# A two-layer hybrid decoder trunk with a mixture of experts: joined compressed attention, a residual parked in memory, and a seventh set of expert buffers

## The edit

- `RING` goes from 6 to 7. The home of expert 3 (and of 10, 17, 24, 31) is now `X` itself. To free it, a new function `park` writes each chunk of `X` to `x_rows` in HBM as soon as that chunk's output projection has been added, and SP reads all of it back when the 32nd gate/up is done. VectorE waits for that before it adds y.
- Down weights 3 and 4 change places in the area; down 3 is asked for in `park`, and homes 3 to 6 in a new `load_second`, down 5 behind the routing tables. The area grows by 1008 columns.
- At a layer's end the two w_in parts are asked for one by one, with the residual's return between them.
- The keys of the compressed branch are laid out as two masked copies side by side, so that one product with all 128 channels gives two heads: 8 products of 64 columns into one bank. Scores are kept 32 apart, the 32nd being zero, so that four heads of a chunk are turned by one transpose: 4 instead of 16. The values are laid out four times along the partitions (the hidden layer is written four times by ScalarE, and `compress_out` multiplies all) and masked by head, so that one product of 256 columns gives a chunk's four heads: 4 instead of 16.
- Copies follow: one of 128x512 for the turned probabilities, two for the outputs.

```diff
-RING = 6
+RING = 7
-            out += [(("cp", "co")[k // 4], c) for c in range(NC)]
+            out += [("cp", 0)] if k == 2 else [("co", i) for i in range(2)]
...
-        wgu = [area(a, [2, KD, FF]) for a in (0, 6144, 25680, 31824, 39008, 17488)]
-        wdn = [area(a, [2, DIM]) for a in (4096, 10240, 29776, 35920, 13392, 15440)]
+        wgu = [area(a, [2, KD, FF]) for a in (0, 6144, 25680)] + [X[:, :, :].rearrange("p c (k f) -> p (c k f)", f=FF)
+                                                                  .rearrange("p (j k f) -> p j k f", j=2, f=FF)] + \
+            [area(a, [2, KD, FF]) for a in (31824, 40016, 17488)]
+        wdn = [area(a, [2, DIM]) for a in (4096, 10240, 29776, 13392, 35920, 37968, 15440)]
...
+                down(l, 4, 0, fixed(4), None)
+            def park(l):
+                for c in range(NC):
+                    for j in range(2):
+                        copied(sp, (l, "wo", c, j))
+                    sp.dma_start(x_rows[P * c:P * (c + 1), :], X[:, c, :]).then_inc(s["x_out"], 16)
                 down(l, 3, 1, fixed(3), None)
             def load_second(l):
-                ready(sp, (l, "wo", NC - 1, 1))
-                for e in (4, 5):
-                    gate_up(l, e, e % 2, fixed(e), None)
-                    down(l, e, e % 2, fixed(e), None)
-            def load_third(l):
+                sp.wait_ge(s["x_out"], 16 * NC * (l + 1))
+                gate_up(l, 3, 1, fixed(3), None)
                 sp.wait_ge(s["h2_out"], 16 * (l + 1))
-                gate_up(l, 3, 1, fixed(3), None)
+                gate_up(l, 4, 0, fixed(4), None)
+                gate_up(l, 5, 1, fixed(5), None)
+                gate_up(l, 6, 0, fixed(6), None)
+                down(l, 6, 0, fixed(6), None)
+                sp.wait_ge(s["route_ready"], l + 1)
+                down(l, 5, 1, fixed(5), None)
...
-                sp.wait_ge(m["y_full"], PEEL - 2)
+                sp.wait_ge(m["y_full"], PEEL - 4)
                 if l + 1 < LAYERS:
-                    for i in range(2):
-                        load_in(l + 1, i)
+                    load_in(l + 1, 0)
+                sp.wait_ge(m["gu_full"], PEEL)
+                sp.dma_start(X[:, :, :], x_rows.rearrange("(c p) n -> p c n", p=P)).then_inc(s["x_back"], 16)
+                sp.wait_ge(m["y_full"], PEEL)
+                if l + 1 < LAYERS:
+                    load_in(l + 1, 1)
...
-                for o in range(2):
-                    t = take(pe, (l, "cs", o))
-                    for c in range(NC):
-                        for i in range(2):
-                            n = (2 * c + i) * NCMP
-                            r = slice(HD * o, HD * (o + 1))
-                            last = pe.matmul(t[:, n:n + NCMP], QKT[r, 4 + i, c * P:(c + 1) * P], KcT[r, :],
-                                             start=True, stop=True)
-                    filled(last, (l, "cs", o))
+                t = take(pe, (l, "cs"))
+                for c in range(NC):
+                    for i in range(2):
+                        n = (2 * c + i) * 2 * CW32
+                        last = pe.matmul(t[:, n:n + 2 * CW32], QKT[:, 4 + i, c * P:(c + 1) * P],
+                                         KcT[:, :, :].rearrange("p o n -> p (o n)"), start=True, stop=True)
+                filled(last, (l, "cs"))
...
-                        for h in range(HEADS):
-                            last = pe.transpose(t[0:NCMP, h * P:(h + 1) * P], Sc[:, i * HEADS + h, :], ident)
+                        for c in range(NC):
+                            last = pe.transpose(t[:, c * P:(c + 1) * P],
+                                                ScP[:, HEADS * c:HEADS * (c + 1), :].rearrange("p h n -> p (h n)"), ident)
...
-                        copied(pe, (l, "cp", i))
-                        for h in range(HEADS):
-                            last = pe.matmul(t[:, h * HD:(h + 1) * HD], PcT[0:NCMP, i * HEADS + h, :], Vc[0:NCMP, :],
-                                             start=True, stop=True)
+                        copied(pe, (l, "cp", 0))
+                        for c in (2 * i, 2 * i + 1):
+                            last = pe.matmul(t[:, (c % 2) * GW:(c % 2 + 1) * GW], PcT[:, c * P:(c + 1) * P],
+                                             Vc[:, :, :].rearrange("p h w -> p (h w)"), start=True, stop=True)
...
+                dve.wait_ge(s["x_back"], 16 * (l + 1))
```

More of the change, by code:

```diff
@@ L86 @@
      [(("q", 6), ("gain", 3))], [(("q", 7), ("gain", 4))]]
-ST = 1760
+ST = 1808
 SLOTS = 64
@@ L166, in psum_plan @@
             add("all", (l, "qk", k))
-        for o in range(2):
-            add("all", (l, "cs", o))
+        add("all", (l, "cs"))
         for kind, i in attention_order():
@@ L332, in build @@
         dec = small(2, NB)
-        nopcell, tmp = small(1), sb("scratch", [P, 2 * HD])
+        nopcell, Hv = small(1), small(HEADS, CW32)
         rbest, rsecond, rmark, gprob, rx1 = (small(NC) for _ in range(5))
@@ L338, in build @@
         rx = (rx0, rx1)
-        group_logits = small(NC, GROUPS, PER_GROUP)
+        group_logits = Hv.rearrange("p c (g e) -> p c g e", g=GROUPS)
         rank, blk, quot = (small(2 * NC) for _ in range(3))
@@ L627, in compress_out @@
             def compress_out(l):
-                for j in range(2):
-                    t = take(pe, (l, "cc", j))
-                    copied(pe, (l, "ch", j))
-                    filled(pe.matmul(t[0:NCMP, 0:HD], Hd[0:HD, j, :], w2[0:HD, j, :], start=True, stop=True),
-                           (l, "cc", j))
+                t = take(pe, (l, "cc", 0))
+                copied(pe, (l, "ch", 0))
+                filled(pe.matmul(t[0:NCMP, 0:HD], Hd[0:HD, :], w2[0:HD, 0, :], start=True, stop=True),
+                       (l, "cc", 0))
+                t = take(pe, (l, "cc", 1))
+                copied(pe, (l, "ch", 1))
+                filled(pe.matmul(t[:, 0:HD], Hv[0:HD, :, :].rearrange("p h n -> p (h n)"), w2[0:HD, 1, :], start=True, stop=True),
+                       (l, "cc", 1))
             def compress_keys(l):
@@ L1867, in experts @@
                     ins.then_inc(s["x_new"], 1)
+            then(dve.memset(KcT[:, :, NCMP:], 0.0))
             dve.wait_ge(s["const_in"], 16)
```

74 lines of the change are left out of this document (42 added, 32 removed).

## The computation

```
h = rmsnorm(x);  P = h @ w_in          # 3476 columns for four mixers of 4 heads x 64
y = concat(diff_attention, mlstm, hgrn2, nsa)
x = x + y @ w_out
x = x + hierarchical_moe(rmsnorm(x))   # 32 experts (4 groups x 8), 2 per token, width 256
```

```
k_cmp = rmsnorm(compress(k_c, 0), k_gain[0]);  v_cmp = compress(v_c, 1)   # 31 x 64 each
s_c   = q . k_cmp - slope * dist;   p_c = softmax over the valid ones, else 0
o_cmp = p_c @ v_cmp                                                       # per head, 64 wide
o     = gate0 * o_cmp + gate1 * o_sel + gate2 * o_win
```

```
act = silu(t @ w_gate[e]) * (t @ w_up[e]) * gate;   out += act @ w_down[e]   # 1024 -> 256 -> 1024
```

## The kernel as it stood

| | us |
|---|---|
| median of 3 runs (lowest, highest) | 1593.77 (1593.23, 1594.39) |
| the profiled execution, its own time | 1592.32 |
| its span, first to last instruction | 1590.4 |
| TensorE (PE) busy | 1385.8, 87% |
| VectorE (DVE) busy | 611.3, 38% |
| ScalarE (ACT) busy | 405.0, 25% |
| mean DMA rate | 185 GB/s; 294.11 MB in all |

### Its profile

How to read it: one execution, slowest core, us unless ns; L and a number is a source line. 1 busy time by engine, 2 the same in 40 slices (tenths; PEclk the granted TensorE clock), 3 DMA queues, 4 the chain that set the end, 5 groups by cost and what they waited for, 6 DMA issues and landing times.

```text
span 1590.4 us, 19984 instructions
## 1 busy us (share of the span) xinstructions
PE 1385.8 (87%) x7666; PEld 879.5 (55%) x7666; DVE 611.3 (38%) x1558; ACT 405.0 (25%) x821; POOL 146.9 (9%) x158
## 2 busy tenths in 40 slices
PE   4999999889895799888479999998898949998883
PEld 3655757767544455555255557576674535554441
DVE  1255427587514122111232643367864152221113
ACT  2231232356322111111123221423562221111110
POOL 0000000000000233222100000000000002332221
PEclk9899898798896899999888998987989959999996
DMA  6110312000445799999721202110006168999994
GB/s 212 53 54 28 109 52 80 0 1 1 145 177 226 281 417 418 419 416 418 300 58 34 75 28 106 54 54 1 1 1 241 80 267 336 416 418 417 419 393 188
DMA packets 80622, 294.11 MB, mean 185 GB/s; under 512 B 24024, under 2 KB 34520, under 8 KB 53008
## 3 DMA queue, kind: packets, MB, share of 16 engines
q1 hardware_dynamic: 69328, 276.01, 44.1%
q0 software_dynamic: 11200, 16.83, 2.9%
HBM read 288.58 MB, written 24.12 MB: 197 GB/s over the span
## 4 chain that ended last, share of the span: by engine, by line
PE 79%; DVE 7%; DMA 5%; issue 5%; SPq 2%; ACT 1%; POOLq 0%; DVEq 0%; POOL 0%; ACTq 0%
PE bank L605 17%; PE bank L867 15%; PE bank L608 8%; PE bank L965 7%; PE bank L851 7%; DMA area<-moe_w_up 4%; PE bank L676 3%; PE bank L661 3%; PE bank L839 2%; PE bank L732 2%; PE bank L670 2%; PE bank L711 2%; PE bank L589 1%; PE bank L883 1%; DVE area L1309 1%
## 5 line engine op out<-in xcount | busy, mean ns | idle before, releaser
L867 PE MATMUL bank<-area 128*64 128x256 f32 x2176 | 273.5, 408 | 39.3 <-issue 34.6
L605 PE MATMUL bank<-area 128*128 128x256 f32 (+3 forms) x896 | 276.7, 472 | 2.3 <-DVE area L1285 2.3
L867 PEld LDWEIGHTS bank<-area 128*64 128x64 f32 x2176 | 174.7, 147 | 115.9 <-issue 48.9
L605 PEld LDWEIGHTS bank<-area 128*128 128x128 f32 x896 | 182.5, 206 | 86.3 <-issue 61.1
L1309 DVE TENSOR_TENSOR area<-bank,C 128x512 f32<-128x512 f32 x70 | 48.5, 692 | 345.5 <-PE bank L839 345.5
L851 PE MATMUL bank<-area 128*64 128x512 f32 x544 | 131.7, 605 | 1.5 <-DVE area L1856 1.5
L608 PE MATMUL bank<-area 128*128 128x512 f32 x288 | 130.6, 611 | 0.0
L965 PE MATMUL bank<-area 128*128 128x512 f32 x256 | 111.2, 593 | 2.6 <-DVE area L1285 2.6
L1102 ACT ACTIVATE area<-bank 64x256 f32<-64x256 f32 x68 | 25.7, 378 | 310.8 <-PE bank L867 310.8
L1004 POOL DMA_INDIRECT area<-h_rows,area x68 | 69.6, 1023 | 289.4 <-PE bank L839 238.1
L985 POOL MEMSET area<- 128x1024 f32 x2 | 1.9, 952 | 993.1 <-PE bank L796 993.1
(11 more groups left out here) (279 smaller groups left out, 1542.4 us busy)
## 6 DMA issues: line engine op xcount, KB each, us to landing
area<-moe_w_gate SPq DMA_DIRECT2D x68, 1024.0 KB
area<-moe_w_up SPq DMA_DIRECT2D x68, 1024.0 KB
area<-moe_w_down SPq DMA_DIRECT2D x68, 1024.0 KB, 27.8
area<-w_in SPq DMA_DIRECT2D x8, 2048.0 KB, 8.1
area<-w_out SPq DMA_DIRECT2D x4, 2048.0 KB, 8.0
area<-y_rows SPq DMA_DIRECT2D x8, 1024.0 KB, 7.9
area<-w_in SPq DMA_DIRECT2D x4, 1040.0 KB, 5.2
area<-alibi SPq DMA_DIRECT2D x2, 2048.0 KB, 8.0
```

The costliest lines, as they stand in the source:

```text
L605: last = pe.matmul(t[:, 0:n], hT[:, k, c * P:(c + 1) * P], w[:, k, a:a + n], start=(k == 0), stop=(k == KD - 1))
L867: last = pe.matmul(psum[2 + u][SLOTS * j:SLOTS * (j + 1), 0:FF], hgT[:, u, k % 4, SLOTS * (k // 4):SLOTS * (k // 4 + 1)], wgu[i][:, j, k, ...
```

## Forecast, written ahead of the run

The DMA queue was taken to end the expert stage, and the compressed branch to sit on attention's chain; 1592.3 - 15.1 + 3.0 + 0.5 - 11.1 = 1569.6 us, 1571 as a median, range 1563 to 1581.

## Timing with the edit

New time over old: 0.9841, so faster.

The changed kernel took 1570.45 us (median of 4 runs, 1559.30 to 1574.68), the kernel before 1594.08 beside it: ratio 0.9841, 95% interval [0.9812, 0.9870], so 25 us less by the ratio and 24 by the medians. The forecast was 1571 in 1563 to 1581. Repeated on two other chips the ratio was 0.983 both times. The total came out, but by luck: three of its terms did not, and their errors cancelled.

The account below looks back on a forecast made before the run.

Parts of the forecast that it names:

- Seventh home: Expert stage: the queue carries one expert less in the stretch it bounds, saving 7.53 us a layer, 15.1 in two.
- Gather 0: Start of expert stage: the first gather meets a full queue but shares it, costing 1.5 us a layer, 3 in all.
- rival 2: Expert stage: gather 0 served only behind the queued weights, 4.7 us a layer, total 1577; chance 0.14.
- The tail: End of first layer's experts: the residual's return delays y's fetch by 0.5 us, once; second layer 0.
- Compressed branch: Attention: scores save 2.75 us, turned probabilities 1.7, outputs 1.2, less 0.1 earlier: 5.55 a layer, 11.1 in two.
- rival 4: Attention: thinner branch leaves TensorE at 1.2 GHz far into later work, so slower, 1605 if half runs cold; chance 0.03.
- rivals 1 and 4: Rival 1: attention gains only 2.75 us a layer as time at 1.2 GHz grows, about 1577; chance 0.13. Rival 4: own line.
- the one copy: Sign for right, compressed branch: one DVE copy of 128x512 appears for the turned probabilities.
- the residual landed ahead of y: Sign for right, end of a layer's experts: x_rows lands before y.
- the score row: Sign for right, compressed branch: the row of L648's successor has 16 records in 3 to 3.5 us.
- the end of attention: Sign for right: attention ends 5 to 6 us sooner after the last qk copy.
- the start of the first block: Sign for right, expert stage: a layer's first block starts within 2 us of its old distance from the tables.

Follow-up runs that it names:

- the home alone: Seven homes and the parked residual with the old compressed branch, against the kernel before: 1589.42 us, 0.9967.
- the gathers first: Changed kernel with the last weights issued only once the first two gathers have landed: 1564.40 us, 0.9808 of the kernel before.
- both repairs: First two gathers ahead of the last weights, w_in's second part behind y's fetches; on the changed kernel 1560.14 us, 0.9772 of the kernel before.
- the scores alone: Kernel before with only the compressed branch's new scores, six homes: 1594.63 us, 0.9992 of the kernel before.
- the other half: Kernel before with only the branch's new turned probabilities and outputs, six homes: 1582.20 us, 0.9906 of the kernel before.
- mended home: Seventh home and parked residual, old compressed branch, gathers ahead of last weights, w_in's second part behind y's fetches: 1581.90 us, 0.9913 of the kernel before.
- the split copies: New compressed branch alone, six homes, with VectorE's one copy split in four and its two in four: 1570.46 us, 0.9845 of the kernel before.

## Afterwards

### Why the total was right and three terms were not

**Seventh home, -7.5 us a layer: right in kind, too large.** The stretch from the first turned rows to the last gate/up shrank by 6.4 and 5.1 us in the two layers of the changed kernel, by 7.2 and 6.4 with the home alone. A part of this is only its late start, since the queue ends it. With the gathers first, from gather 0's issue on, it is 5.4 us and 3.7. With both repairs the home brought 13.9 us [9.6, 18.2] in all, 12.8 at equal clock, for 15.1 forecast. The condition stated for it, that TensorE catches up with the queue before the stage ends, holds: the last gate/up of the changed kernel waited 1.67 us for a weight.

**Gather 0, +1.5 a layer: the step that failed.** "I expect it to share" is refuted: it took 3.8 us more in each layer, 7.6 in all. The rows were turned only when the queue had run dry, which was rival 2's mechanism. Its price of 4.7 took the whole way from the gather's issue to the queue's end as delay; that way was nearly 6 us (514.92 to between 520.5 and 521), but an empty queue too takes 2.98 us of it. That the gathers kept up with the blocks in the full stretch proved nothing, since there each had up to 13.3 us until its rows were turned and gather 0 has none to spare. By the Trainium skill (DMA: Bandwidth & Descriptors, Queues, rings and completion order) an engine drains a whole packet of one row before it turns to the next, some 5 us of delay a layer by the estimate made ahead. The measured 3.8 lies between 1.5 and that; the direction agrees, but since the queue drained at the same moment the run can't tell the packet rule from plain waiting for the end.

**The tail, +0.5 once: failed, 3.2.** I let the residual's return compete with y's fetch and found slack. What was late was one step earlier: the last scatter itself stood behind w_in's second part in a full queue, and y's fetch waits for it. Moving that one transfer brought the distance back to 2.26 us. That it costs nothing in the second layer was right.

**Compressed branch, -5.55 a layer: right at equal clock (-11.4 and -12.2 in all), wrong as a time (-23).** The single rows came out: 3.66 us of scores (forecast 3.2; 1.97 in the second layer), one copy of 0.68, outputs in 1.78 (forecast between 1.8 and 3.6, and it was the low end). But the split did not: the scores alone brought 2.5 us in both layers, not 5.5, the other half 10.0, not 5.8. In the profile of the scores alone the 2.3 us a layer are there up to the first output product; where the mean of its runs loses a part of them is open. That the sum of the two halves agrees with the forecast is in part luck too. The forecast priced instructions and took TensorE's clock behind them as given. In the kernel before the granted clock fell behind the narrow output products, and with the wide ones this fall is gone. The step that failed is the "against" of rival 4, that the later work is not touched: its instructions were not, its clock was, in the other direction than rivals 1 and 4 had it.

**The sum.** Forecast: -15.1 + 3.0 + 0.5 - 11.1 = -22.7. From the runs at equal clock: -12.8 (mended home) + 6.1 (gathers) + 2.9 (w_in) - 11.8 (branch, mean of two) = -15.6, measured -16.3 and -18.0. The clock adds (0.9046 - 0.8967) x 11.6 per 0.01 = -9.2 us. So I was some 7 us too good on the transfers (-11.6 forecast, -4.9 measured with the home alone) and left out 9 us of clock. That the two nearly cancel is luck.

**The signs set ahead.** Of those for right, the one copy came, and the residual landed ahead of y (at most 26.7 us after its issue at 745.59, and y was asked for at 778.06). Missed were the score row (3.66 and 1.97 us for 3 to 3.5), the end of attention (from the first score product to the output projection 7.5 and 13.7 us shorter for 5 to 6), the start of the first block (3.8 us late for 2 at most) and the last gate/up (6.4 and 5.1 us sooner for 7 to 8). Of those for wrong one came: the wait for gather 0's rows, 6.75 us from its issue on.

**What stays open.** Why the clock falls where it does. That it no longer falls right behind the output products is shown by the halves and the split copies. But this fall alone is too small for the 9 us: in both layers of the kernel before's first profile the clock lost 0.14 of the 12 us, which by estimate is 1.7 us a layer. The rest must lie in falls elsewhere, and two are seen to come and go: the later one in attention, missing in four of eighteen layers with the new products and in none of ten with the old, and falls ahead of the second layer's scores, where the stretch from y's fetch took about 307 us in four profiles and 311 to 313 in ten, old and new kernels in both groups. Why the mean clock of the changed kernel is the higher one is therefore shown only in part. No experiment here moved these falls on purpose.

### What to carry to other kernels

Where a stage is bound by a full queue, look for the small transfers that stand on the chain at its two edges: the first gathers and the last scatter came 11 us late in sum, and the additional buffers won 5 us instead of 14. Moving the transfers that stood ahead of them gave back 6 and 3 at equal clock, each by itself, on the changed kernel (5 together), and 8 together where the buffers were the only change. Before pricing a change on TensorE by its instructions alone, read the granted clock of the stretch behind it in windows of a few microseconds; if it falls there, the way the instructions are cut may decide that fall, though not those further on. And when a kernel's runs spread, set time against clock before averaging: two numbers per kernel tell apart what medians mix.

### What the runs showed of the hardware that I had not expected

- A profile of one execution is not a sample of the mean. The profile of scores alone took 1579.3 us where the median of its 12 runs was 1594.6; the clock of that run was 0.908 against a mean of 0.896.
- Sixteen products with 31 channels, 64 columns wide, with 16 narrow transposes ahead, were followed by a fall of the granted clock in all ten layers; four with 128 channels, 256 wide, with 4 transposes ahead, for the same result in none of eighteen (0.57 to 0.86 against 0.97 to 1.00 over the 12 us).
- The issue of one 2 MB transfer, the residual's return, held SP for 13.0 us when the queue was full, and for 0.38 in the second layer. w_in's second part, 2 MB too, took 2.63 right behind it, and 0.44 behind y's fetches in the kernel that has it there.
- A gather of 128 rows took 3.0 us from issue to turned rows with the queue empty and 6.7 to 7.3 behind a queue that had nearly 6 us of weights left.
